# A decoder layer: stores of rotated units issued by SyncE, and three small reorderings

## The diff under test

Four edits. SyncE issues the stores of the rotated units, at fixed places ahead of its loads of weight chunks, in place of ScalarE. The rounding of the memory input may begin once TensorE has read the low part of x up to its second block of k in the last half (before: the fourth); its low part still waits for the fourth. ScalarE copies the first two tiles of transposes of the first GEMM ahead of each residual load. In the last tile's last normalisation, the small steps stand before the subtraction of the mean, which is cut into two halves.

```diff
+            def store_roped(r):
+                _, what, hf = ROPE[r]
+                tok = slice(hf * HALF, (hf + 1) * HALF)
+                for part in range(2):
+                    for h in range(2):
+                        row = (BIAS_COLUMN[what] + h) * P
+                        if part == 0:
+                            sp.wait_ge(q_rounded, 2 * r + h + 1)
+                            src = q_hi[h][:].bitcast(F32)
+                        else:
+                            roped_split(sp, r, h)
+                            src = roped[r % 2][h][:]
+                        sp.dma_start(qk_dram[part, row:row + P, tok], src).then_inc(qk_stored[r % 2], 16)
...
             for c in range(2, C_MLP + 2):
+                for r in {5: (0, 1), 6: (2, 3), 7: (4, 5), 8: (6, 7, 8, 9), 10: (10, 11), 11: (12, 13)}.get(c, ()):
+                    store_roped(r)
                 if c == C_DQ:
...
-                    elif n == N_HALVES - 1 and k == NK // 2 - 1:
+                    elif n == N_HALVES - 1 and k in (1, 3):
                         mm.then_inc(x_lo_used, 1)
...
-            def store_roped(r, part, h):
...
-                act.dma_start(qk_dram[part, row:row + P, tok], src).then_inc(qk_stored[r % 2], 16)
...
                     round_roped(r, h)
-                    store_roped(r, 0, h)
                 for n in carried[2:]:
                     rectify_scores(n)
-                if r < POOL_SPLIT:
-                    store_low(r)
...
-                    if v % 2 == 0 and r > POOL_SPLIT:
-                        store_low(r - 1)
...
-                if n == 4:
-                    store_low(len(ROPE) - 1)
...
+            round_groups(T_O, 0)
             normalised(act, 2 * NT - 1)
             load_x(0)
+            round_groups(T_O + 2, 1)
             load_x(1)
-            round_groups(T_O, 0)
-            round_groups(T_O + 2, 1)
...
             def split_mem():
                 dve.wait_ge(mem_hi_done, 1)
+                dve.wait_ge(x_lo_used, 2)
                 dve.tensor_tensor(mem_lo[:], mem_raw[:], mem_hi[:].bitcast(F32), ALU.subtract)\
                     .then_inc(mem_lo_done, 1)
...
-                c3 = then(dve.scalar_tensor_tensor(out=h_buf[:, t, :], in0=h_buf[:, t, :],
-                                                   scalar=mean_var[s][:, 0:1], in1=gamma[:],
-                                                   op0=ALU.subtract, op1=ALU.mult))
+                if t < NT - 1:
+                    c3 = then(dve.scalar_tensor_tensor(out=h_buf[:, t, :], in0=h_buf[:, t, :],
+                                                       scalar=mean_var[s][:, 0:1], in1=gamma[:],
+                                                       op0=ALU.subtract, op1=ALU.mult))
                 dve.wait_ge(dve_step, max(c1, c2))
                 chain(dve.scalar_tensor_tensor(out=newton[:], in0=rstd0[:], scalar=rstd0[:], in1=var_eps[:],
                                                op0=ALU.mult, op1=ALU.mult))
                 chain(dve.tensor_scalar(newton2[:], newton[:], -0.5, 1.5, ALU.mult, ALU.add))
-                dve.wait_ge(dve_step, c3)
                 if t < NT - 1:
+                    dve.wait_ge(dve_step, c3)
...
-                chain(dve.tensor_tensor(last_rstd[s][:], newton2[:], rstd0[:], ALU.mult))
+                ready = then(dve.tensor_tensor(last_rstd[s][:], newton2[:], rstd0[:], ALU.mult))
+                centred = [then(dve.scalar_tensor_tensor(out=h_buf[:, t, col], in0=h_buf[:, t, col],
+                                                         scalar=mean_var[s][:, 0:1], in1=gamma[:, col],
+                                                         op0=ALU.subtract, op1=ALU.mult))
+                           for col in (slice(0, HALF), slice(HALF, D))]
                 for half in range(2):
                     col = slice(half * HALF, (half + 1) * HALF)
+                    dve.wait_ge(dve_step, max(ready, centred[half]))
                     dve.scalar_tensor_tensor(out=h_buf[:, t, col], in0=h_buf[:, t, col], scalar=last_rstd[s][:],
                                              in1=beta[:, col], op0=ALU.mult, op1=ALU.add).then_inc(ln_done, 1)
```

More of the change, by code:

```diff
@@ L1375, in move_roped @@
                     round_roped(r, h)
-                    store_roped(r, 0, h)
                 for n in carried[2:]:
                     rectify_scores(n)
-                if r < POOL_SPLIT:
-                    store_low(r)
-            def store_low(r):
-                for h in range(2):
-                    store_roped(r, 1, h)
             def round_mem():
```

## What the kernel has to compute

```python
proj = h @ w_in[l] + b_in[l]
dq, dk, dv, iq, ik, iw, sq, sk, sv = jnp.split(proj, offsets, axis=-1)
# dq, dk, iq, ik, sq, sk are rotated (apply_rope)
o_dsa = dsa_sparse_attention(dq, dk, dv, iq, ik, iw)   # ReLU indexer, top 256 keys, softmax
o_swa = swa_sink_attention(sq, sk, sv, swa_sinks[l])   # window 128, a sink for each head
mix = jnp.concatenate([o_dsa, o_swa], axis=-1) @ w_o[l]
h = layer_norm(DEEPNORM_ALPHA * h + mix, ln1_g[l], ln1_b[l])
c = memory_cross_attention(h, mem, wq_mem[l], wk_mem[l], wv_mem[l], wo_mem[l])
h = layer_norm(DEEPNORM_ALPHA * h + c, ln2_g[l], ln2_b[l])
m = squared_relu_mlp(h, w_up[l], w_down[l])
h = layer_norm(DEEPNORM_ALPHA * h + m, ln3_g[l], ln3_b[l])
```

## Where the time went without the edit

| quantity | value |
|---|---|
| median of 3 runs | 1495.01 us (1494.51 to 1497.05) |
| profiled execution, its own time | 1492.25 us |
| span of that execution | 1490.4 us |
| granted TensorE clock, mean | 0.996 of full speed |
| TensorE busy | 1446.6 us (97%) |
| VectorE busy | 1070.5 us (72%) |
| GpSimd busy | 750.9 us (50%) |
| ScalarE busy | 499.6 us (34%) |
| stores of rotated units | 28 of q_hi, 28 of roped, 256 KB each, issued by ScalarE |
| query loads | 176, 64 KB each, issued by SyncE |

### One profiled run, no edit

The page is one execution under the profiler, slowest core; times in us unless marked ns, Lnnn a source line. Parts: engine busy times, 40 slices in busy tenths (PEclk is TensorE's granted clock), DMA queues, the critical chain, the costliest instruction groups (busy, mean ns, idle before and its releaser), DMA issues.

```text
span 1490.4 us, 21072 instructions
## 1 busy us (share of the span) xinstructions
PE 1446.6 (97%) x7552; PEld 1233.3 (83%) x7552; DVE 1070.5 (72%) x2090; ACT 499.6 (34%) x1050; POOL 750.9 (50%) x583
## 2 busy tenths in 40 slices
PE   7999898999899999999999999999999999999997
PEld 7878788999899887888878788888888888888885
DVE  6678999888985335944339577776778777777757
ACT  3135688988876511222102211111111111111111
POOL 4340368677500033043430676766677767877612
PEclk9999999999999999999999999999999999999999
DMA  6446266666310043021110002020201111020202
GB/s 246 165 146 170 86 218 193 180 189 205 118 33 1 22 170 99 22 85 57 57 57 29 27 31 85 13 82 21 85 29 58 56 57 57 29 85 1 85 29 85
DMA packets 61478, 128.98 MB, mean 87 GB/s; under 512 B 6976, under 2 KB 34112, under 8 KB 53696
## 3 DMA queue, kind: packets, MB, share of 16 engines
q1 hardware_dynamic: 51008, 108.76, 22.2%
q10 hardware_dynamic: 10368, 18.88, 3.6%
HBM read 100.35 MB, written 27.26 MB: 86 GB/s over the span
## 4 chain that ended last, share of the span: by engine, by line
PE 90%; DVE 6%; POOL 2%; issue 1%; ACT 1%; DMA 0%; ACTq 0%; DVEq 0%; SPq 0%; POOLq 0%
PE banks L903 25%; PE banks L905 25%; PE banks L904 25%; PE banks L1112 4%; PE banks L960 2%; PE banks L961 2%; PE banks L1099 2%; PE banks L1121 2%; PE banks L1068 2%; POOL w_lo L814 1%; DVE score L1817 1%; PE banks L1048 1%; POOL w_hi L809 1%; DMA raw<-w_v_dram 0%; DVE h_buf L2196 0%
## 5 line engine op out<-in xcount | busy, mean ns | idle before, releaser
L809 POOL TENSOR_SCALAR w_hi<-raw 128x512 fp32r<-128x512 f32 x156 | 103.7, 692 | 407.2 <-PE banks L905 212.0
L2321 DVE TENSOR_TENSOR h_buf<-h_buf,banks 128x512 f32<-128x512 f32 x320 | 202.7, 679 | 13.1 <-PE banks L905 9.7
L814 POOL TENSOR_TENSOR w_lo<-raw,w_hi 128x512 fp32r<-128x512 f32 x156 | 206.9, 1358 | 0.0
L903 PE MATMUL banks<-act_hi,w_hi 128*128 128x512 f32 x512 | 199.9, 390 | 1.7 <-DVE act_lo L2175 1.7
L905 PE MATMUL banks<-act_hi,w_lo 128*128 128x512 f32 x512 | 199.9, 390 | 0.0
L904 PE MATMUL banks<-act_lo,w_hi 128*128 128x512 f32 x512 | 199.8, 390 | 0.0
L903 PE MATMUL banks<-seven_hi,hid_hi 128*128 128x512 f32 x392 | 152.6, 389 | 0.0
L904 PE MATMUL banks<-seven_lo,hid_hi 128*128 128x512 f32 x392 | 152.5, 389 | 0.0
L905 PE MATMUL banks<-seven_hi,hid_lo 128*128 128x512 f32 x392 | 152.5, 389 | 0.0
L903 PE MATMUL banks<-w_hi,act_hi 128*128 128x512 f32 x384 | 152.1, 396 | 0.0
L905 PE MATMUL banks<-w_hi,act_lo 128*128 128x512 f32 x384 | 149.8, 390 | 0.0
(11 more groups left out here) (221 smaller groups left out, 3481.6 us busy)
## 6 DMA issues: line engine op xcount, KB each, us to landing
raw<-w_down_dram SPq DMA_DIRECT2D x16, 1024.0 KB, 4.8
raw_up<-w_up_dram SPq DMA_DIRECT2D x14, 1024.0 KB, 4.8
q_tile<-qk_dram SPq DMA_DIRECT2D x176, 64.0 KB, 2.6
qk_dram<-q_hi ACTq DMA_DIRECT2D x28, 256.0 KB, 2.1
qk_dram<-roped ACTq DMA_DIRECT2D x28, 256.0 KB, 2.5
x_raw<-x_t_dram SPq DMA_DIRECT2D x8, 512.0 KB, 8.7
raw<-wk_mem_dram SPq DMA_DIRECT2D x4, 1024.0 KB, 5.3
raw<-wv_mem_dram SPq DMA_DIRECT2D x4, 1024.0 KB, 5.7
```

The lines of the kernel that those rows point to most:

```text
L809: pool.tensor_scalar(w_hi[s][:, col], source[:, col], 1.0, 1.0, ALU.mult, ALU.mult)\
L814: pool.tensor_tensor(w_lo[s][:, col], source[:, col], w_hi[s][:, col].bitcast(F32), ALU.subtract).then_inc(w_ready, 1)
L903: pe.matmul(dst, lh, rh, start=(first and n == 0), stop=False)
L2321: ins = dve.tensor_tensor(out, out, ring_m[g % 6][:], ALU.add if way > 0 else ALU.subtract)
```

## A guess before measuring

The prediction took TensorE, busy for 97% of the span, to bound the kernel. Gains of 1.1 (memory input), 0.9 (first GEMM), 0.4 (last normalisation) and 0.5 us (index scores) summed to 2.9 us: 1492.1 us, range 1489.5 to 1495.3.

## Timing with the edit

The edit cost 0.66% of the run time.

The changed kernel took 1503.02 us (median of 6 runs, 1502.36 to 1509.16) beside 1494.47 us for the kernel before (6 runs). It is slower by 8.5 us. The ratio, estimated over the single runs, is 1.0066, 95% interval 1.0052 to 1.008; the two medians alone give 1.0057. The profiled execution has a span of 1500.7 us, 10.3 us more than before.

A forecast was written before the change was run, and what follows sets the result against it.

The forecast's parts named there:

- The step that failed: SyncE holds units 10 and 11 behind 12.01 us of query loads; unit 11's rounding slips about 3.5 us, hidden by double buffers.
- The forecast's way to a slower end: Stores queued behind query loads keep a TensorE bank occupied, about 3.5 us in each of two units, some 1499 us; slower 0.08.
- The memory input rounded sooner: Memory input rounded two steps of k sooner, about 1.3 us; TensorE's 1.1 us wait for its low part all won.
- Copies ahead of two load issues at the first GEMM: At the first GEMM, ScalarE's two load issues no longer precede its first copy, for which TensorE waits: 0.9 us gained.
- The small steps of the tail placed sooner: In the last normalisation, the Newton step of 1.21 us goes ahead of the wide subtraction: 0.4 of a possible 1.0 us.
- ScalarE freed from issuing stores: Issuing 56 stores elsewhere frees ScalarE to rectify index scores: 0.5 of TensorE's 3.5 us wait for a score gained.

## Looking back

### Why the prediction was wrong

The forecast was 1492.1 us, faster by 2.9; measured were 1503.02 us, slower by 8.5. The main cause of the outcome: SyncE issued the stores of rotated unit 10 behind two 1 MB weight loads, and they took 8.3 to 10.0 us to land. With nothing changed but these stores being issued 1.0 us sooner, ahead of the two loads, they landed in 2.1 to 3.5 us and the kernel took 1495.54 us: 7.5 of the 8.5 us came back.

- *The step that failed: units 10 and 11 are held back behind query loads, the rounding of unit 11 slips by about 3.5 us, and the double buffers hide it.* It priced only the hold at issue and had no term for the landing. And it counted on a second buffer that is not there: the rotated tiles are double, but the rounded high part q_hi has one buffer for each half of a unit, and the kernel rounds a unit only once all four stores of the unit just before it have landed. The rounding of unit 11 came at 219.17 us against 206.98 before, of which some 2.5 us was lateness carried in from earlier. Nothing hid it: VectorE needs a count that stands behind the rounding in ScalarE's order, and the next rotation stands behind that in VectorE's, so ScalarE was idle 9.57 us, VectorE 6.92, TensorE 5.7. TensorE's granted clock was 0.89 over those 30 us where it had been 1.00: twelve matmuls behind the wait took 5.2 us, where twelve at 0.23 us take 2.8. Wait and slow matmuls come to some 8.1 us, an estimate from these rows, near the 7.5 us that came back.
- *The forecast's way to a slower end: stores behind query loads hold a bank, about 7 us in all.* It had the right effect and the wrong place; that its size was near is luck. With the stores still behind all the query loads, but ahead of the two weight loads, TensorE did not wait for a rotation between 200 and 240 us.
- *Not seen, and so put at nothing: the index keys.* SyncE's program put the stores of units 2 and 3 ahead of the loads of the index keys, which before had been issued at 64.18 us; after, the first was issued at 81.22 us, and the first queries behind them at 85.06 against 83.34. TensorE waited 3.4 us ahead of the first index score, not 1.1. With the keys alone loaded ahead of those stores the wait was 0.9 us and the time 1499.24 us, 3.8 us below the change. With unit 10 already stored ahead of the two weight loads, the keys brought only 1.3 us more (1495.54 to 1494.21 us), and the intervals overlap.
- *The memory input rounded sooner, counted at 1.1 us:* it brought nothing. With ScalarE's stores kept and only the three small edits made (memory input, first GEMM, tail), TensorE's wait is still 1.1 us, since ScalarE comes straight from its counts to the rounding at 224.49 us, as it did before at 224.73 us. The step took the semaphore in the code for the last thing waited for.
- *Copies ahead of two load issues at the first GEMM, counted at 0.9 us:* 1.29 us in the trace (3.03 us from first transpose to first matmul against 4.32). The 0.90 us of both issues went, and so did the wait for VectorE's h_buf that stood ahead of them.
- *The small steps of the tail placed sooner, counted at 0.4 us:* 0.2 us. With the three small edits alone the span ends 9.46 us after TensorE's last matmul, against 9.67. The step two behind Newton's took 1.00 us there, from 1486.35 to 1487.35 us, and GpSimd's additions ran from 1484.85 to 1487.33 us: the hold-up ends with them, as it did before (1486.02 and 1486.00 us). The Trainium skill, page "SBUF — State Buffer", section "Who interferes with whom", says that a VectorE instruction with two inputs in SBUF contends with a GpSimd instruction that reads SBUF; the traces agree, with both ends within 0.02 us.
- *ScalarE freed from issuing stores, counted at 0.5 us:* not shown as time. TensorE's largest row of waits for a score fell from 3.5 to 3.1 us in the changed kernel, and it is 3.1 us too where SyncE stores unit 10 ahead of the two weight loads and loads the index keys first; but that kernel took 1494.21 us, against 1492.64 us with ScalarE's stores kept and the three small edits, and whether the two differ is open.

So of the four terms two, the first GEMM and the tail, show a gain in the traces. The three small edits together brought 1.65 us (1492.64 against 1494.29 us), and the moved stores cost 10.4 us (1503.02 against 1492.64). With unit 10 stored ahead of the two weight loads and the index keys loaded ahead of the stores of units 2 and 3, the kernel took 1494.21 us, level with before.

### What to carry to other kernels

When a store is moved to another queue, price its landing, not only its issue: look at what large transfers will have been issued just ahead of it, and who waits for the store to land. Ask of each buffer on the way whether it is double: here the rotated tiles were and their rounded parts were not. An in-order engine that waits for a store passes the wait on to all that stands behind it, even to work that has nothing to do with the store; follow that chain to the bottleneck before calling a double buffer enough. Ahead of moving a step earlier, check in the timeline that its engine is idle just before it; if it comes straight from other work, the semaphore was not what held it.

### What the runs showed of the hardware

A change of 1.0 us in issue time changed the landing of 256 KB stores from 8.3 to 10.0 us to 2.1 to 3.5 us, by whether they were issued behind or ahead of two 1 MB loads. Which queue they were in made no such difference. In the kernel before, unit 11's stores left from ScalarE's queue 1.6 to 5.4 us after the second of the same two loads was issued on SyncE's, and landed in 5.2 to 7.3 us, slower than unit 10's from the same queue ahead of the loads (2.7 to 4.0 us):

```profile
L1336 ACTq DMA_DIRECT2D qk_dram<-q_hi x2: 326/326/327, 207.6 to 208.7; - x2
L1336 ACTq DMA_DIRECT2D qk_dram<-roped x2: 326/450/574, 211.1 to 211.4; - x2
...
DMA to landing us min/median/max: 5.2/6.5/7.3
```

In the kernel with unit 10 stored ahead of the loads, unit 11's stores left from SyncE's own queue 3.1 to 5.8 us after the second load, and landed in 6.2 to 6.4 us:

```profile
L666 SPq DMA_DIRECT2D qk_dram<-q_hi x2: 326/458/591, 212.0 to 212.6; - x2
L666 SPq DMA_DIRECT2D qk_dram<-roped x2: 511/547/583, 213.4 to 214.7; - x2
...
DMA to landing us min/median/max: 6.2/6.3/6.4
```

Counted from the issue of the second load, ScalarE's stores of the kernel before had landed after 8.9 to 11.5 us, and SyncE's stores of unit 10 in the changed kernel after 8.8 to 12.1 us. The Trainium skill, page "DMA: Bandwidth & Descriptors", section "Queues, rings and completion order", states that SyncE and ScalarE each have a ring of their own on the same 16 DMA engines, that an engine consumes a ring's descriptors in order, and that it takes turns between rings. By taking turns one would look for stores in the other ring to land sooner after the loads than stores in the loads' own; the measured figures do not show that, and they decide here. What held the stores up inside the DMA engines is not shown.

A short idle stretch of TensorE cost more than its own length: in the two kernels with a wait of 5.7 or 5.8 us for the rotation the granted clock was 0.89 over 30 us, and in those without it 1.00 in the same window.
